# Routing work per tile inside the attention's loop, with the row factor on the logits

### Which function is being tuned?

```python
x = x + memory_attention(rmsnorm(x, g_xattn), mem_k, mem_v, w_xq, w_xo)
t = rmsnorm(x, g_ffn)                      # x * rsqrt(mean(x*x) + eps) * g_ffn
g_logits = t @ w_group + b_group           # 4 columns
e_logits = t @ w_router + b_router         # 16 columns
# top group, then the top two experts inside it, and their gates
y = sum over the two experts of gate * (silu(t @ w_gate[e]) * (t @ w_up[e])) @ w_down[e]
x = x + y
```

### What does the change do?

The scaling, store, turn and logits of one tile a pass move into the attention's loop. TensorE turns the unscaled rows of `X`. The gain `g_ffn` is multiplied into the router's weights once, and the row factor and the bias are applied to the listed logits by VectorE (`listed`), which puts them in SBUF. `xs` has two buffers of its own instead of six. The routing's constants are loaded as soon as the sample rows are done. What remains behind the loop is the last prompt tile.

```diff
-XS = 6
+XS = 2
@@ attention_stage, sp_program
-        sp.wait_ge(sq_ok, TH0 + NT)
+        sp.wait_ge(x2_ok, 1)
         load_routing_buffers(sp, io, keep)
@@ attention_stage, pool_program
+            if n >= 3:
+                row_factors(pool, n - 3)
+        for n in range(NT - 3, TS):
+            row_factors(pool, n)
@@ attention_stage, act_program, the loop over t
-            if t == TS - 1:
-                start_routing(act)
+            if t >= 1:
+                row_turned(act, t - 1)
+                row_logits(act, t - 1)
+            if t < TS:
+                row_square(act, t)
@@ attention_stage, dve_program, the loop over t
-            if t == TS - 1:
-                scaled(dve, 0)
-                scaled(dve, 1)
-            if t == TS:
-                for n in range(2, XS):
-                    scaled(dve, n)
             if t >= 1:
                 for h in range(2):
-                    if t == TS and h == 1:
-                        scaled(dve, XS)
-                        scaled(dve, XS + 1)
                     dve.wait_ge(out_ps, 2 * (t - 1) + h + 1)
...
+            if t >= 2:
+                listed(dve, t - 2)
+            if t < TS:
+                scaled(dve, t)
@@ attention_stage, pe_program, the loop over t
-            if t == TS - 1:
-                turn_scaled(pe, 0)
-            for n in range(2):
-                out(t, n)
+            out(t, 0)
+            row_turn(pe, t)
+            out(t, 1)
+            row_logits(pe, t)
+            if t:
+                row_list(pe, t - 1)
@@ routing_stage
+    def row_turned(act, n):
+        act.wait_ge(tr_ps, NT + n + 1)
+        if n >= 1:
+            act.wait_ge(lg_ps, n)
+        act.copy(hT[:, :, :], ps[:, 4:6, :].rearrange("p b (c t) -> p (b c) t", t=P)).then_inc(hT_ok, 1)
+        act.wait_ge(xs_ok, n + 1)
+        act.dma_start(h_dram[ORD[n] * P:(ORD[n] + 1) * P, :], xs[n % XS]).then_inc(h_st[n % XS], 16)
...
+    def row_turn(pe, n):
...
         for c in range(KC):
-            last = pe.transpose(ps[:, BT(n).start + c // 4, c % 4 * P:(c % 4 + 1) * P], xs[n % XS][:, c * P:(c + 1) * P],
-                                ident[:, :])
+            last = pe.transpose(ps[:, 4 + c // 4, c % 4 * P:(c % 4 + 1) * P], X[:, ORD[n], c * P:(c + 1) * P], ident[:, :])
...
+    def listed(dve, n):
+        dve.wait_ge(lgt_ps, n + 1)
+        dve.wait_ge(r_ok, 2 * NT + 2 * n + 2)
+        dve.scalar_tensor_tensor(out=lgS[:, n, :], in0=row, scalar=st[:, 4 * n + 2:4 * n + 3], in1=brow[:, :],
+                                 op0=ALU.mult, op1=ALU.add).then_inc(lgS_ok, 1)
...
     def act_program(act):
...
+        row_square(act, TS)
+        row_turned(act, TS)
+        act.copy(before_b[:, :], before[:, :]).then_inc(bf_ok, 1)
+        act.copy(irow_b[:, :], irow).then_inc(bf_ok, 1)
+        row_logits(act, TS)
...
     def dve_program(dve):
-        scaled(dve, NT - 1)
+        scaled(dve, TS)
+        listed(dve, TS - 1)
+        listed(dve, TS)
...
     def pe_program(pe):
+        row_turn(pe, TS)
+        row_logits_ps(pe, TS)
+        row_list(pe, TS - 1)
+        row_list(pe, TS)
```

More of the change, by code:

```diff
@@ L674, in front_stage @@
     keep["front"] = dict(c_ld=c_ld, v_ps=v_ps, z_ps=z_ps, u_ps=u_ps, y_ps=y_ps, aT_ps=aT_ps, out_ps=out_ps, x1_ok=x1_ok, x1_st=x1_st, kT_st=kT_st, cv_st=cv_st,
-                         smp_st=smp_st, tr_ps=tr_ps, hTh_ok=hTh_ok, hT_ok=hT_ok, sq_ok=sq_ok, r_ok=r_ok, const_ok=const_ok, u_ok=u_ok, yh_ok=yh_ok, junk=junk)
+                         smp_st=smp_st, tr_ps=tr_ps, hTh_ok=hTh_ok, hT_ok=hT_ok, sq_ok=sq_ok, r_ok=r_ok, vsq_ok=vsq_ok, vr_ok=vr_ok, aT_ok=aT_ok, const_ok=const_ok, u_ok=u_ok, yh_ok=yh_ok, junk=junk)
     return sp_program, pool_program, act_program, dve_program, pe_program
@@ L709, in attention_stage @@
     pTh, pTl = at("pTh", [P, KC, P], 4, F32R), at("pTl", [P, KC, P], 8, F32R)
-    junk = [at(f"junk{i}", [P, D], (170, 178)[i], BF16) for i in range(2)]
+    junk = [at(f"junk{i}", [P, D], (170, 168)[i], BF16) for i in range(2)]
     st, sm, gxs = keep["ast"], keep["asm"], keep["gxs"]
@@ L787, in sp_program, with pool_program @@
         load_x(7, 2)
-        sp.wait_ge(sq_ok, TH0 + NT)
+        sp.wait_ge(x2_ok, 1)
         load_routing_buffers(sp, io, keep)
-    def pool_program(pool):
+    def pool_program(pool, row_factors):
         pool.wait_ge(F["c_ld"], 16)
@@ L816, in act_early, with act_program @@
         act.activation(F["junk"][:, :], xS[:, :], ACT.Square, accum_out=st[:, 0:1]).then_inc(sq_ok, 1)
-    def act_program(act, start_routing):
+    def act_program(act, routing):
+        row_square, row_turned, row_logits = routing
         def square(t):
             act.wait_ge(x_ld[0 if t < 3 else 1 if t < 7 else 2], (48, 64, 16)[0 if t < 3 else 1 if t < 7 else 2])
+            if t == 2:
+                act.wait_ge(outS_ps, 1)
             act.wait_ge(sq_ok, TH0 + t + 1)
@@ L903, in dve_early, with dve_program @@
                           ALU.mult).then_inc(hS_ok, 1)
-    def dve_program(dve, scaled):
+    def dve_program(dve, routing):
+        scaled, listed = routing
         def fold_lo(k):
@@ L1034, in pe_early, with pe_program @@
             last.then_inc(qS_ps, 1)
-    def pe_program(pe, turn_scaled):
+    def pe_program(pe, routing):
+        row_turn, row_logits, row_list = routing
         def fold(k):
@@ L1123, in turn_probs @@
             pe.wait_ge(pT_ok, t) if t else pe.wait_ge(oT_ok, 2)
+            if t:
+                pe.wait_ge(keep["lgT_ok"], t)
+            if t >= 2:
+                pe.wait_ge(keep["lgS_ok"], t - 1)
             for j in range(KC):
@@ L1199, in routing_buffers @@
     sb("wr", [P, KC, NLP])
-    sb("bcol", [P, 1])
+    sb("brow", [P, NL2])
     sb("stack", [P, NL2])
@@ L1210, in load_routing_buffers @@
     consts = [(keep["gffn"][:, :], io["g_ffn"].to_broadcast([P, D])), (keep["wr"][:, :, :], io["w_r"]),
-              (keep["bcol"][:, :], io["b_r"]), (keep["stack"][:, :], io["stack"]), (keep["before"][:, :], io["before"]),
+              (keep["brow"][:, :], io["b_r"].to_broadcast([P, NL2])), (keep["stack"][:, :], io["stack"]), (keep["before"][:, :], io["before"]),
               (keep["cst"][:, :], io["cst"].to_broadcast([P, NCST])), (keep["tok"][:, :], io["tok"]),
@@ L1237, in routing_stage @@
     ORD = [TS] + list(range(TS))
-    gffn, wr, bcol, stack, before, cst, tok, pad, c_ld = (
-        keep[n] for n in ("gffn", "wr", "bcol", "stack", "before", "cst", "tok", "pad", "rc_ld"))
+    gffn, wr, brow, stack, before, cst, tok, pad, c_ld = (
+        keep[n] for n in ("gffn", "wr", "brow", "stack", "before", "cst", "tok", "pad", "rc_ld"))
     place = {"a": base + 144 * KB, "b": base + 32 * KB, "c": base + 56 * KB}
@@ L1250, in sb @@
         return t
-    hT = [nc.alloc_sbuf_tensor_at(f"r_hT{i}", [P, KC, P], F32, offset=base + (12 + 4 * i) * KB) for i in range(2)]
-    lgT = sb("a", "lgT", [P, NT, P])
+    hT = nc.alloc_sbuf_tensor_at("r_hT", [P, KC, P], F32, offset=base)
+    lgT = [nc.alloc_sbuf_tensor_at(f"r_lgT{i}", [P, P], F32, offset=base + 28 * KB + 512 * i) for i in range(2)]
+    lgS = nc.alloc_sbuf_tensor_at("r_lgS", [P, NT, NL2], F32, offset=base + 29 * KB)
+    st = nc.alloc_sbuf_tensor_at("r_st", [P, 4 * NT], F32, offset=base + 30 * KB - 256)
+    junk = nc.alloc_sbuf_tensor_at("r_junk", [P, D], BF16, offset=base + 30 * KB)
     ones_b, before_b = sb("a", "ones_b", [P, P], BF16), sb("a", "before_b", [P, P], BF16)
-    junk = sb("a", "junk", [P, D], BF16)
-    st = sb("a", "st", [P, 4 * NT])
     big_b = sb("b", "big_b", [P, K2, P], BF16)
@@ L1286, in routing_stage @@
     ones_ok, h_st = sem("ones_ok"), keep["h_st"]
[L1288 to L1291, removed]
+    sq_ok, r_ok, tr_ps, hT_ok, wr_ok = (keep["front"][n] for n in ("vsq_ok", "vr_ok", "aT_ps", "aT_ok", "const_ok"))
+    lgT_ok, lgS_ok = keep["lgT_ok"], keep["lgS_ok"]
+    (xs_ok, lg_ps, lgt_ps, bf_ok, step_ok, d_ok, e_ok, M_ok, cnt_ps, A_ok, pA_ok, nA_ok, big_ok, idx_ps, G_ok,
+     gate_ps) = (sem(n) for n in ("xs_ok", "lg_ps", "lgt_ps", "bf_ok", "step_ok", "d_ok", "e_ok", "M_ok", "cnt_ps",
                                   "A_ok", "pA_ok", "nA_ok", "big_ok", "idx_ps", "G_ok", "gate_ps"))
@@ L1299, in routing_stage @@
     moves, irow, nrow, p1 = cst[:, c:c + NE], cst[:, c + NE:c + NE + P], cst[:, c + NE + P:c + NE + P + K2], pad[:, 1:2]
-    BT = lambda n: slice(4, 6) if n % 2 else slice(0, 2)
-    logit = lambda n: ps[:, (2, 3, 6)[n % 3], 0:P]
-    lg = ps[:, 7, 0:NT * NL2].rearrange("p (t n) -> p t n", n=NL2)
+    logit, row = ps[:, 4, 0:P], ps[:, 5, 0:NL2]
+    lg = lgS[:, :, :]
     rank, total = ps[:, 6, 0:NT * NE].rearrange("p (t e) -> p t e", e=NE), ps[:, 6, NT * NE:(NT + 1) * NE]
@@ L1332, in sp_program, with row_factors @@
         sp.wait_ge(keep["acc_st"], 16 * NT)
+        sp.wait_ge(tr_ps, 2 * NT)
         sp.dma_start(X[:, TS - 1, :], io["g_final"].to_broadcast([P, D])).then_inc(keep["front"]["c_ld"], 16)
+    def row_factors(pool, n):
```

(103 more changed lines are left out.)

### Where does the old version spend its time?

How to read it: one execution, slowest core, us unless ns; L and a number is a source line. 1 busy time by engine, 2 the same in 40 slices (tenths; PEclk the granted TensorE clock), 3 DMA queues, 4 the chain that set the end, 5 groups by cost and what they waited for, 6 DMA issues and landing times.

```text
span 984.5 us, 13630 instructions
## 1 busy us (share of the span) xinstructions
PE 914.6 (93%) x4762; PEld 741.7 (75%) x4762; DVE 455.8 (46%) x582; ACT 355.4 (36%) x521; POOL 235.5 (24%) x245
## 2 busy tenths in 40 slices
PE   6998999999999999989899999994699989999995
PEld 5787888888888867646688888873587877788874
DVE  5665221122212113432323332346968797877884
ACT  6854121112111112312322221345236575565652
POOL 0011000000000100000000110120335576877784
PEclk8999999999999999999999999996799999999998
DMA  9983001100110696662000003494368879786722
GB/s 379 379 299 118 22 33 43 43 22 23 43 43 7 238 404 283 271 242 104 4 1 0 1 14 149 163 346 155 92 201 332 332 263 348 247 305 226 268 65 89
DMA packets 42315, 162.34 MB, mean 165 GB/s; under 512 B 11945, under 2 KB 16425, under 8 KB 31736
## 3 DMA queue, kind: packets, MB, share of 16 engines
q1 hardware_dynamic: 25728, 129.32, 35.2%
q0 software_dynamic: 15216, 27.33, 8.0%
q10 hardware_dynamic: 1296, 4.72, 1.2%
HBM read 144.51 MB, written 44.71 MB: 192 GB/s over the span
## 4 chain that ended last, share of the span: by engine, by line
PE 71%; DVE 8%; DMA 8%; issue 5%; ACT 4%; POOL 2%; DVEq 1%; ACTq 1%; SPq 0%; POOLq 0%
PE ps L1637 12%; PE ps L1639 12%; PE ps L1638 12%; PE ps L565 5%; PE ps L567 5%; PE ps L566 5%; DMA acc_rows<-x,idxr 3%; PE ps L1052 3%; DMA t_ring<-in_vc 2%; ACT Wh L1805 2%; DMA x<-acc_rows,idx 2%; DVE Wl L1862 2%; PE ps L548 2%; PE ps L549 2%; PE ps L550 2%
## 5 line engine op out<-in xcount | busy, mean ns | idle before, releaser
L1862 DVE TENSOR_TENSOR Wl<-raw,Wh x45 | 102.8, 2295 | 40.4 <-ACT Wh L1805 40.4
L1805 ACT CAST Wh<-raw x45 | 85.4, 1910 | 14.1 <-issue 11.8
L1637 PE MATMUL ps<-Wh,e_xTh 128*128 (+1 forms) x216 | 87.7, 406 | 1.2 <-DVE e_xTl L1867 1.2
L565 PE MATMUL ps<-f_win_h,f_hTh 128*128 128x512 f32 x216 | 85.9, 398 | 0.6 <-DVE f_hTl L457 0.6
L1638 PE MATMUL ps<-Wl,e_xTh 128*128 (+1 forms) x216 | 85.1, 394 | 0.0
L1639 PE MATMUL ps<-Wh,e_xTl 128*128 (+1 forms) x216 | 84.9, 393 | 0.0
L567 PE MATMUL ps<-f_win_l,f_hTh 128*128 128x512 f32 x216 | 84.3, 390 | 0.0
L566 PE MATMUL ps<-f_win_h,f_hTl 128*128 128x512 f32 x216 | 84.1, 389 | 0.0
L274 POOL TENSOR_SCALAR f_st<-f_st 128x1 f32<-128x1 f32 x20 | 4.3, 217 | 269.9 <-ACT f_junk L354 223.2
L1723 POOL DMA_INDIRECT xg<-h_rows,idx x28 | 45.3, 1620 | 50.6 <-DVE idx L1582 29.2
L1637 PE MATMUL ps<-f_rg_h,f_cTh 128*128 128x512 f32 x144 | 56.7, 394 | 0.0
(11 more groups left out here) (318 smaller groups left out, 2012.4 us busy)
## 6 DMA issues: line engine op xcount, KB each, us to landing
raw<-in_w_e SPq DMA_DIRECT2D x48, 1024.0 KB, 6.9
t_ring<-in_kc SPq DMA_DIRECT2D x8, 1024.0 KB, 12.7
t_ring<-in_vc SPq DMA_DIRECT2D x8, 1024.0 KB, 8.5
f_win_raw<-in_w_in SPq DMA_DIRECT2D x3, 2048.0 KB, 22.7
f_xin<-in_x SPq DMA_DIRECT2D x9, 512.0 KB, 3.6
x_rows<-f_xin SPq DMA_DIRECT2D x9, 512.0 KB, 2.6
acc_rows<-x SPq DMA_DIRECT2D x9, 512.0 KB, 6.0
f_rg_raw<-in_w_out SPq DMA_DIRECT2D x2, 2048.0 KB, 10.1
```

The source lines that it names most:

```text
L565: pe.matmul(ps[:, bank, :], hTh[:, c, :], win_h[i][:, c, :], start=(c == 0), stop=False)
L1637: pe.matmul(out, xh, wh, start=(n == 0), stop=False)
L1805: act.copy(Wh[q][:, ds(off, PIECE)], raw[q][:, ds(off, PIECE)]).then_inc(hi_ok[q], 1)
L1862: dve.tensor_tensor(Wl[q][:, ds(off, PIECE)], raw[q][:, ds(off, PIECE)], Wh[q][:, ds(off, PIECE)].bitcast(F32), ALU.subtract).then_inc(lo_ ...
```

### What were the times without the change?

| | us |
|---|---|
| median of three runs | 993.13 |
| lowest and highest | 988.38 and 993.29 |
| span of the profiled execution | 984.5 |
| TensorE busy | 914.6 (93%) |
| VectorE busy | 455.8 (46%) |
| ScalarE busy | 355.4 (36%) |
| GpSimd busy | 235.5 (24%) |
| chain that ended last: TensorE / VectorE / DMA | 71% / 8% / 8% |

### What did the forecast say?

TensorE was taken to bound the attention's loop; 13.3 us added, less 0.9 us beside the addition, plus a 5.7 us chain made 18.1 us against 17.0 us, about 1 us later: no change that can be told, 994.5 us, range 985 to 1002 us.

### Did it help?

New time over old: 1.009, so slower.

The changed kernel took 999.24 us (median; 994.93 to 1001.64) against 991.53 us for the kernel before in the same rounds: 1.009 times the time, 95% interval 1.0067 to 1.0113. It is slower by some 7.7 us between the medians, which is 0.8%.

The account below looks back on a forecast made before the run.

Parts of the forecast that it names:

- the forecast sum: From loop to first selection step: 13.3 - 0.9 + 5.7 = 18.1 us instead of 17.0 us, about 1 us later.
- TensorE bounds the loop: In the attention's loop: one tile takes 23.60 us with TensorE busy throughout, so added work lengthens it.
- seven turns, eight logits and seven lists: Routing work moved into the attention's loop: 7 x 0.92 + 8 x 0.57 + 7 x 0.33 = 13.3 us on TensorE.
- the loop has no hole: In the attention's loop: TensorE has no idle time to take the moved work, so the loop grows by 13.3 us.
- one tile's chain of 5.7 us: Behind the loop: last scaling, store issue, two casts, logits copy, list of 0.33 us and its scaling; estimated 5.7 us.
- none of them does: Behind the loop: VectorE, ScalarE and the stores gain room, and none of these sets the end; no size given.
- the strongest way to slower: In the loop: square, factor and scaling hold VectorE and ScalarE, delaying probabilities; 1 us a tile, about 1003 us.
- selection, index lists and experts stay as they are: Behind the routing: these stay unchanged; last weight loads start some 12 us later, ahead of the idle stretch where they land.

### Why was the prediction right in its range and wrong in its size?

The forecast was no change that can be told, 994.5 us in a range of 985 to 1002 us. The time, 999.24 us, lies in the range, but the kernel is slower by 0.9%, clear of noise, and the forecast sum said 1.1 us where the trace shows 7.1 us (187.89 to 195.03 us from the first pass's remainder of the probabilities to the first selection step). The likeliest case should have been slower; it had been given a chance of 0.24. That the range holds the time is owed to its width of 17 us, not to the sum.

**The main cause has two parts.**

- TensorE's work was moved into a loop that TensorE already filled. Six passes grew from 141.28 to 152.58 us, and with the seventh pass's share (1.91 us, the growth of a pass: 25.46 against 23.55 us) and the last turn (0.79 us) the loop took in an estimated 14.0 us, while the stretch behind it fell from 17.11 to 6.44 us and gave back 10.7 us. With the second part below removed (TensorE's idle time in the last pass filled with spare turns, the last square and scaling put behind the last probabilities) the kernel still took 1.0038 times the time before (1.0013 to 1.0063), and 4.3 of the 7.1 us were left in the trace.
- In the last pass TensorE has nothing to do while the last tile's probabilities are copied by ScalarE and their remainder is made by VectorE (the split): a hole. The change takes away the turn of the routing that ran in this hole and puts a square ahead of that copy and a scaling ahead of that remainder. The wait grew from 1.49 to 2.99 us, some 0.87 us by the missing turn and some 0.63 us by the scaling; the square was done in time. The twelve products behind the wait ran at a granted clock of 0.50, the 1.2 GHz level, 0.43 us apart instead of 0.23 us. With the hole filled by 24 spare turns they ran at full clock, and the products took 2.43 us less. That the square and scaling cost time by their place is shown with TensorE's part put back behind the loop, though there they held the split up by 2.17 us, more than in the changed kernel: it took 1.0036 (1.0019 to 1.0053), and with both moved behind the probabilities the time was that of before, 1.0008 (0.9987 to 1.003).

**Point by point.**

- That TensorE bounds the loop and work added to it counts at full price: right. The pass is 25.46 us with TensorE busy for 25.46 us.
- That seven turns, eight logits and seven lists add 13.3 us, of which 0.9 us run beside the last addition: too small. The sum to the end of the products, 12.4 us, left out that the routing's first turn cost nothing before, since it stood in the hole of the last pass; it costs 0.9 us now. And a turn, a logit product and a list cost 1.91 us a pass rather than 1.82 us. Together 14.0 us, an excess of 1.6 us.
- That the loop has no hole: the step that failed. It was taken from one window of 23.60 us in the middle of the loop, which has none, but the last pass has one. The hand-overs and the clock there cost 3.8 us: between the last two splits of probabilities 1.1 us beyond the work (20.25 against 17.20 us, less 1.91 us), which are TensorE's wait of 0.42 us for listed logits and the scaling, and 2.7 us in the products behind (15.76 against 12.30 us, less the turn's 0.79 us), nearly all of it the clock.
- That one tile's chain of 5.7 us is left behind the loop: close. From the end of the loop's products to the first selection step it is 6.44 us, and the chain runs as told: scaling, issue of the store, two casts, copy of the last logits, list. So VectorE, ScalarE and the store's issue do set the end there now, where the forecast said that none of them does. The stretch behind the loop gives back 10.7 us instead of 11.3 us, and this 0.6 us with the 1.6 and 3.8 us above is what lies between the forecast 1.1 us and the 7.1 us. The chain of waits after:

```profile
682.21 1.30 DVE xs L1477
683.53 0.33 ACTq L1374
...
684.10 0.29 ACT r_irow_b L1386
684.39 0.17 ACT r_lgT L1380
...
684.61 0.41 PE ps L1437 x2
685.02 0.02 issue
685.05 0.24 DVE r_lgS L1484
```

- That the strongest way to slower is the row work holding VectorE and ScalarE when TensorE wants the probabilities, 1 us a tile: the right mechanism in the wrong place. From the first to the seventh remainder it costs nothing that shows: with the row work in the loop and TensorE's part behind it, a pass is 23.55 us as before. It acts in the last pass alone, where no scores lie between the addition and the turn of the probabilities. The first scaling did wait for the routing's constants (VectorE was idle for 5.16 us), but it ended 2.61 us before the first remainder started. The 1003 us that the forecast gave for it lie outside its own range.
- That selection, index lists and experts stay as they are: right, 312.44 and 312.63 us from the first selection step to the end.

What stays open: whether the changed kernel's empty hole would let the clock fall without the scaling's 0.63 us, since the run that moved the scaling filled the hole too; in the kernel before an empty hole of 2.36 us did not. In the run meant to price the first turn by itself (the kernel before with that turn behind the loop, 1.0045) the turn also held back a buffer and with it the last addition, and the clock fell behind the loop, so that price rests on the trace of the hole, not on a run. And the times of the run with the hole filled fell by 3.9 us, its trace by 2.1 us; the intervals overlap, and which is nearer was not settled.

### What carries over to other kernels?

Moving work into a loop that one engine fills is worth no more than the idle time of that engine where the work came from (here some 1.2 us: 15.78 us busy of 17.00 us); count that first, and count what ran free in a hole there. Then read the first and the last pass by themselves: in the last one the next tile's work that hides every hand-over is missing, so side work must stand behind the hand-over in program order, and a filler may be worth keeping in the hole.

### What did the runs show of the hardware?

A wait of TensorE of 2.99 us in a dense stretch cost more than itself: in both traces of the changed kernel the twelve products behind it ran at half the granted clock, and so did some behind a wait of 3.64 us; behind waits of 0.37, 1.49 and 2.36 us in the same place none did. The Trainium skill, "TensorE: Matmul & The Clock Gate", Part 1, says that the array is throttled by default and that activity releases it to full clock; the trace agrees, with a granted clock of 0.50 behind the wait and 1.00 where spare turns of the identity filled it. The longest wait alone does not tell what follows: behind the loop, in the kernel before with its first turn moved there, the granted clock was 0.60 from 668.70 to 673.00 us, after waits of 0.23, 1.28 and 2.01 us close together.

The same wait need not cost the same in each execution. Behind a wait of 1.10 us the last tile's logits took 0.65 us in the changed kernel and 0.98 us with its hole filled, with a granted clock of 1.00 and 0.53 there. A wait of 3.41 us ahead of the first scores stands in the traces before and after alike. The stretch from the last step ahead of it to the first remainder took 12.82 us in the trace before and 15.40 us in that of a kernel with the same code up to there, with a granted clock of 1.00 and 0.86 from 475 to 500 us.
